# mLSTM stage of a two-layer backbone: the product of the first merge moved between the transposes of the weights and the value product

### What is the reference?

```python
def _mlstm_scan(q, k, v, ig, lf, c0, n0, m0):
    ...
    def step(carry, xs):
        c, n, m = carry
        ...
        m_t = jnp.maximum(bc + m[..., None], dmc)
        w_inter = jnp.exp(bc + m[..., None] - m_t)
        p = jnp.exp(dc - m_t[..., None]) * qkc
        num = (w_inter[..., None] * jnp.einsum("bhtd,bhde->bhte", qc, c)
               + jnp.einsum("bhts,bhse->bhte", p, vc))
        den = w_inter * jnp.einsum("bhtd,bhd->bht", qc, n) + jnp.sum(p, axis=-1)
        h = num / jnp.maximum(jnp.abs(den), jnp.exp(-m_t))[..., None]
        ...
        c = w_prev[..., None, None] * c + jnp.einsum("bhsd,bhse->bhde", kc * w_tok[..., None], vc)
        n = w_prev[..., None] * n + jnp.einsum("bhs,bhsd->bhd", w_tok, kc)
        return (c, n, m_new), h
...
    mixed = (jax.nn.sigmoid(ga) * (ya @ lw["w_branch_a"])
             + jax.nn.sigmoid(gb) * (yb @ lw["w_branch_b"])
             + jax.nn.sigmoid(gc) * (yc @ lw["w_branch_c"]))
```

### What does the change do?

On TensorE alone, `product_of_a(b)` is issued after the four transposes of P of batch b instead of before them. Before, block 0 came ahead of the first batch and block b + 1 at the end of batch b, behind the score products of batch b + 1. The products of blocks 6 and 7 stay behind the last batch. The instructions of the other engines and their order are not changed.

```diff
                 mlstm_row(0)
                 mlstm_qk(0)
                 gate_of_a(0)
-                product_of_a(0)
                 for b, (t, d, g) in enumerate(BATCHES):
                     pe.wait_ge(done["ml_dve"], at("ml_dve", l, ("P", b)))
                     for h in range(H):
                         ins = tr(PS[:, 2, 128 * h:128 * h + 128], Pm[:, h, :])
                     ins.then_inc(T["ml_pe"].mark(("pt", b)), 1)
+                    product_of_a(b)
                     pe.wait_ge(done["ml_act"], at("ml_act", l, ("ptc", b)))
                     for h in range(H):
                         ins = mm(PS[:, 3 + h // 2, (h % 2) * VA:(h % 2) * VA + 129], PTm[:, h, :], v_aug[:, t, h, 0:129],
...
                     gate_of_a(b + 1)
                     if b + 1 < NB:
                         mlstm_qk(b + 1)
-                    product_of_a(b + 1)
+                product_of_a(NB)
                 gate_of_a(KT - 1)
                 product_of_a(KT - 1)
```

### What does the profiler show before the change?

One profiled execution on the slowest core, in us unless ns is written; L12 is line 12 of the kernel. 1 busy time (PEld: TensorE's weight loads), 2 busy tenths in 40 slices (PEclk: granted clock), 3 DMA queues, 4 the chain that ended last, 5 costly groups with the idle time before them and its releaser, 6 DMA issues.

```text
span 1853.0 us, 27270 instructions
## 1 busy us (share of the span) xinstructions
PE 1710.4 (92%) x11525; PEld 974.3 (53%) x11525; DVE 686.6 (37%) x1550; ACT 446.1 (24%) x978; POOL 181.8 (10%) x233
## 2 busy tenths in 40 slices
PE   6988999999899989998989799999999999899996
PEld 4556764555565554342455577545555655534333
DVE  2564412672441132322356363227625311422223
ACT  3443320111230023121245233201113200222113
POOL 2024410000000030000001252100100001000000
PEclk8999999999999999999999899999999999999998
DMA  9336412204205237999961651230131233399993
GB/s 315 140 132 235 149 52 91 46 27 144 81 11 222 96 99 321 426 430 429 416 258 46 226 198 47 97 91 23 57 136 46 91 136 137 137 422 429 429 431 138
DMA packets 98121, 344.50 MB, mean 186 GB/s; under 512 B 23162, under 2 KB 25426, under 8 KB 85584
## 3 DMA queue, kind: packets, MB, share of 16 engines
q1 hardware_dynamic: 95120, 338.50, 47.4%
q0 software_dynamic: 2880, 4.25, 1.0%
HBM read 339.33 MB, written 3.41 MB: 185 GB/s over the span
## 4 chain that ended last, share of the span: by engine, by line
PE 80%; DMA 8%; ACT 4%; DVE 3%; issue 3%; PEld 1%; POOL 1%; DVEq 0%; SPq 0%; PEldq 0%; ACTq 0%
PE PS L771 19%; PE PS L1616 9%; PE PS L882 6%; PE PS L1505 5%; PE PS L778 4%; DMA arena<-in_w_expert_up_dram 4%; DMA ring<-in_w_expert_up_dram 4%; PE PS L1638 3%; PE PS L754 3%; PE PS L1278 2%; PE PS L1392 2%; PE PS L1129 2%; PE PS L1476 2%; PE PS L819 2%; ACT arena L1709 2%
## 5 line engine op out<-in xcount | busy, mean ns | idle before, releaser
L771 PE MATMUL PS<-hT,ring 128*128 128x384 f32 x1088 | 362.2, 488 | 13.9 <-DVE arena L2543 6.3
L1709 ACT ACTIVATE arena<-PS 128x256 f32<-128x256 f32 (+6 forms) x380 | 160.2, 446 | 568.6 <-PE PS L754 257.0
L771 PEld LDWEIGHTS PS<-hT,ring 128*128 128x128 f32 x1088 | 204.3, 190 | 161.0 <-issue 10.8
L1616 PE MATMUL PS<-ring,arena 128*48 128x512 f32 x640 | 195.9, 616 | 12.3 <-DMA ring<-in_w_expert_up_dram 12.3
L1616 PE MATMUL PS<-arena 128*48 128x512 f32 x384 | 130.9, 596 | 6.3 <-DMA arena<-in_w_expert_up_dram 4.7
L882 PE MATMUL PS<-hT,ring 128*128 128x384 f32 x384 | 133.2, 503 | 3.6 <-ACT hT L1742 3.6
L1616 PEld LDWEIGHTS PS<-ring,arena 128*48 128x48 f32 x640 | 50.7, 126 | 114.6 <-issue 111.9
L2695 DVE TENSOR_TENSOR hT<-hT,PS 48x512 f32<-48x512 f32 x32 | 34.4, 1076 | 188.8 <-ACT hT L2027 188.6
L882 PEld LDWEIGHTS PS<-hT,ring 128*128 128x128 f32 x384 | 74.3, 196 | 55.7 <-issue 6.1
L1505 PE MATMUL PS<-arena,ring 128*128 128x384 f32 x256 | 87.8, 498 | 0.0
L778 PE MATMUL PS<-ring,hT 128*128 128x512 f32 x192 | 83.2, 593 | 0.5 <-issue 0.5
(11 more groups left out here) (352 smaller groups left out, 2314.7 us busy)
## 6 DMA issues: line engine op xcount, KB each, us to landing
ring<-in_w_in_dram SPq DMA_DIRECT2D x26, 2048.0 KB, 9.3
ring<-in_ada_w_dram SPq DMA_DIRECT2D x24, 2048.0 KB, 10.8
ring<-in_w_expert_gate_dram SPq DMA_DIRECT2D x24, 2048.0 KB, 12.2
ring<-in_w_expert_down_dram SPq DMA_DIRECT2D x18, 2048.0 KB, 18.2
arena<-in_w_expert_up_dram SPq DMA_DIRECT2D x16, 2048.0 KB, 16.7
ring<-in_w_expert_up_dram SPq DMA_DIRECT2D x16, 2048.0 KB, 16.3
arena<-in_w_expert_down_dram SPq DMA_DIRECT2D x14, 2048.0 KB, 21.1
arena<-in_w_expert_gate_dram SPq DMA_DIRECT2D x8, 2048.0 KB, 24.4
```

What stands on the lines that cost most here:

```text
L771: ins = mm(out, w[:, k, 128 * c:128 * c + 128], hT[:, k, :], start=k == 0, stop=k == KT - 1)
L1616: ins = mm(PS[64 * n:64 * n + ROWS, e % 2, :], xsT[:, k, e, :], block_view(b)[:, k, :], start=k == 0, stop=k == KT - 1)
L1709: return f(out, in_, ACT.Copy)
```

### How long did it take before?

| what | value |
|---|---|
| median of 3 runs | 1855.88 us (1853.3 to 1860.35) |
| the profiled execution | 1854.84 us, span 1853.0 us |
| TensorE matmul busy | 1710.4 us, 92% |
| VectorE busy | 686.6 us, 37% |
| ScalarE busy | 446.1 us, 24% |
| mean granted TensorE clock | 0.978 |
| chain that ended last | PE 80%, DMA 8%, ACT 4%, DVE 3%, issue 3% |

### What was expected?

TensorE was taken to carry the chain of waits; per layer -1.29 + 0.43 + 1.20 + 1.14 + 1.29 + 1.90 = +4.67 us, two layers +9.3 us, giving 1865 us, between 1859 and 1869.

### What happened to the run time?

Change in run time: +0.66%.

| | before | after |
|---|---|---|
| median | 1854.14 us (7 runs) | 1866.9 us (7 runs, 1861.8 to 1871.02) |
| ratio | | 1.0066, 95% interval 1.005 to 1.0081 |
| span of the profiled execution | 1853.0 us | 1867.3 us |
| mean granted TensorE clock there | 0.978 | 0.974 |

The kernel became 12.8 us slower, 0.66% by the ratio. The engines have the same work as before. What changed is what TensorE waits for and, at three places of the profiled execution, the clock that it was granted. The merge product is `product_of_a` (L1278), the value product the multiplication with the values (L1310). These are waits of TensorE in the kernel before and after, over both layers: what waited, on whom, us in total, times, longest.

The account below looks back on a forecast made before the run.

Parts of the forecast that it names:

- The closed gap: Between transposes and value product: the merge product fills the 0.69 us gap, six times a layer, 8.3 us over both layers.
- The gain in the first batch: First batch: transposes also cover the gate's activation (0.50 us), so the value product starts about 1.29 us earlier.
- The price of the longer loop: TensorE-VectorE loop: transposes wait for P, later steps come 2.8 us later; last pair 15.19 against 13.29 us, +1.90.
- The case that the prediction gave for a faster kernel: VectorE has P ready whenever score products end; only closed gaps remain, -8.3 us, 1847.6 us; chance of faster 0.04.
- the later stages give nothing back: Later stages start behind this chain on TensorE, their weight loads behind buffers it frees; nothing expected back.

### Why was the prediction right, and which terms were off?

The forecast was slower, 1865 us between 1859 and 1869: +9.3 us on the 1855.88 us known then. The time is 1866.9 us, +12.8 on the 1854.14 us of all seven runs before. The main cause of the slowdown is the one forecast. The merge product (`product_of_a`) was what TensorE did while VectorE worked towards the weights P. Behind the transposes of P it no longer covers that time, and it delays the next row sum, from which VectorE's next P starts: the loop from one P to the next over both engines got longer. So TensorE now waits for P in five of six batches a layer, 19.1 us in ten waits. Against that stand 8.2 us of closed gaps in front of the value product (the multiplication with the values), 0.9 us of idle time around the gate's activation in the two first batches (0.67 us each before, 0.23 after), and 3.2 us that the twelve value products run shorter (0.89 in place of 1.16 us). That leaves about 6.8 us. With TensorE's clock held up by extra matmuls in the waits, the two mLSTM stages, one a layer, were in fact 6.7 us longer than before. The other 5.1 of the 11.8 us that they grew by are TensorE's clock, which fell behind three of the new waits. With half the product put back ahead of the wait the kernel took 1847.39 us, and with VectorE's normalisation moved out of the way of P it took 1852.09 us, while the same move changed nothing in the old order (1855.38 against 1853.95).

Point by point:

- The closed gap was right. The 0.69 us in front of each value product, twelve times, 8.2 us, was gone in the trace after.
- The gain in the first batch was right: the value product was to start 1.29 us earlier, and it started 9.29 us behind the first row sum, before 10.58. The next row sum came 1.39 us earlier.
- The price of the longer loop was mis-sized. With the gains it was summed to +4.67 us a layer; the stage without clock loss grew by 3.17 us in the second layer and 3.54 in the first. The sum charged the value product as it ran after an idle gap, 1.16 us. Directly behind the merge product it took 0.89, 0.27 less in each of five loops, 1.35 a layer, which leaves 3.32; 0.10 more came in the first batch. In the first layer one P started 0.35 us later than in the second, as it did before the change, where TensorE did not wait for it. The trace shows the value product's weight loads starting before the merge product has ended (at 342.71 us in the first batch; the product ends at 343.20 on the chain):

```profile
342.71 1.18 PEld L1310 LDWEIGHTS PS<-arena 128*128 128x128 f32 x8
```

The Trainium skill, "TensorE: Matmul & The Clock Gate", section "Architectural detail: the array is 16× 32×32, not 1× 128×128", says that the queue can pull weight loads ahead of matmuls in flight; this row agrees. That the overlap is what saves the 0.27 us fits, but no run shows it by itself.

- One term was missing: the clock. In the profiled execution three merge products ran at half the granted clock behind waits of 1.79, 2.70 and 2.69 us, 1.7 us lost each time (4.28 instead of 2.58 us on the chain; in the third the transposes lost a part of it). That is 5.1 of the 11.8 us that the two stages grew. With extra matmuls in these waits the products took 2.75 us in the timeline, as the fast ones had, and the kernel 1859.95 us.
- That the total came so close is in part luck. The loop was charged 2.6 us too much (9.3 against 6.7) and the clock 5.1 too little, so the two errors partly cancel. With the extra matmuls, and so without this loss of clock, the kernel took 1859.95 us, just inside the lower end of the range.
- The case that the prediction gave for a faster kernel was wrong as a mechanism. It let P be ready when the score products end, as in the first batch, which would leave only the closed gaps, -8.3 us. But P is the score products times the decays, so it can't be ready before them; in the first batch too VectorE began it 4.0 us behind them, and TensorE did not wait only because the gate product stands between. With the normalisation out of the way, TensorE still waited 0.85 us for P in each later batch (8.5 us in ten waits): the changed order trades a gap of 0.69 us for one of 0.85.
- That the later stages give nothing back fits: the stages grew by 11.8 us, the time by 12.8 (9 to 15 by its interval). The spans of the two profiled executions differ by 14.3 us. The other 2.5 lie outside the stages: 2.6 ahead of the first, 1.2 behind the second, and between them the kernel after was 1.4 us faster. Ahead of the first stage both kernels issue the same instructions: the first row sum came at 331.11 us before and at 333.74 after, and at 330.38 to 333.99 in the six profiled executions of all kernels here. So that part is the spread from execution to execution and not the change; what the other two parts are no run tells.

### What carries over to other kernels?

In this kernel, independent work between two dependent steps was worth most where the longest wait is, and moving it into a short gap opened the one that it had covered. Sum both gaps around the loop that another engine closes, and where the filler can be split, give each gap its share: two of four matmuls on each side of P made the kernel faster by 0.5%. A wait that is opened on TensorE can cost more than its length, if the clock falls behind it: here 1.7 us each time.

### What did the runs show of the hardware?

In the changed order the granted clock fell to half behind idle waits of TensorE of only 1.79, 2.70 and 2.69 us, and stayed there for most of the product that followed. Waits of 1.86, 1.93 and 2.28 us in the same execution were followed by products at full clock (2.75 us), and so was the wait of 1.79 us in the same batch of the second layer:

```profile
1294.01 0.66 PE L754 MATMUL PS<-const,arena 128*128 128x128 f32 x4 [1.79 <-DVE arena L2408]
1294.51 2.75 PE L1278 MATMUL PS<-arena,ring 128*128 128x384 f32 x8
```

So the length of the wait alone did not decide it. The Trainium skill, "TensorE: Matmul & The Clock Gate", section "Part 1: The HAM clock gate", says that the throttled state is the default and that activity releases it; the falls behind idle waits, and the return to 0.98 while TensorE was busy without a break (384.50 to 388.00 us), agree with that. Of the seven runs after, the two of 1867.3 and 1869.2 us span had mean clocks of 0.974 and 0.973, the two of 1859.9 and 1863.4 us had 0.979 and 0.980: a part of the spread goes with the clock.
